# Attention values in a streaming encoder block: probabilities applied to the tokens, then to the unsplit value weights

**Profiler page.** The page is one execution under the profiler, slowest core; times in us unless marked ns, Lnnn a source line. Parts: engine busy times, 40 slices in busy tenths (PEclk is TensorE's granted clock), DMA queues, the critical chain, the costliest instruction groups (busy, mean ns, idle before and its releaser), DMA issues.

```text
span 814.6 us, 7180 instructions; the slowest of 8 cores (810.3 to 814.6 us)
## 1 busy us (share of the span) xinstructions
PE 681.9 (84%) x3086; PEld 301.6 (37%) x3086; DVE 148.6 (18%) x246; ACT 134.6 (17%) x214; POOL 10.6 (1%) x20
## 2 busy tenths in 40 slices
PE   8999999889999999999999996666666666666665
PEld 4655444433355485568633331111111111111111
DVE  4672488110311241112011000000000000000000
ACT  4672323310312322122100000000000000000000
POOL 0000000000220000000000000000000000000000
PEclk9999999999999999999999999999999999999999
DMA  8999999999999999999999999999999999999995
GB/s 253 339 345 337 335 344 345 347 330 343 343 318 339 346 344 345 331 315 344 345 342 332 344 344 345 341 334 346 340 349 335 344 342 346 334 348 341 343 340 186
DMA packets 38766, 272.09 MB, mean 334 GB/s; under 512 B 4432, under 2 KB 4688, under 8 KB 6224
## 3 DMA queue, kind: packets, MB, share of 16 engines
q1 hardware_dynamic: 38736, 271.65, 97.8%
HBM read 271.11 MB, written 0.52 MB: 333 GB/s over the span
## 4 chain that ended last, share of the span: by engine, by line
DMA 47%; PE 46%; DVE 4%; SPq 1%; ACT 1%; issue 1%; DVEq 0%; ACTq 0%
DMA raw<-w 47%; PE banks L792 23%; PE banks L836 4%; PE banks L837 4%; PE banks L838 4%; PE banks L823 2%; PE banks L825 2%; PE banks L824 2%; PE banks L798 1%; PE banks L785 1%; DVE xc L1096 1%; PE banks L682 1%; PE banks L705 0%; PE banks L731 0%; SPq L583 0%
## 5 line engine op out<-in xcount | busy, mean ns | idle before, releaser
L792 PE MATMUL banks<-raw,f_st 128*64 128x512 f32 x512 | 125.5, 612 | 72.5 <-DMA raw<-w 70.4
L792 PE MATMUL banks<-raw,h2T 128*64 128x512 f32 x512 | 119.8, 601 | 42.0 <-DMA raw<-w 36.3
L792 PE MATMUL banks<-raw,own 128*64 128x512 f32 x576 | 133.6, 599 | 6.6 <-DMA raw<-w 5.8
L792 PEld LDWEIGHTS banks<-raw,f_st 128*64 128x64 f32 x512 | 31.5, 137 | 165.1 <-DMA raw<-w 124.3
L792 PEld LDWEIGHTS banks<-raw,h2T 128*64 128x64 f32 x512 | 33.3, 136 | 122.9 <-DMA raw<-w 64.9
L1113 DVE TENSOR_TENSOR w_lo<-raw,w_hi 128x512 fp32r<-128x512 f32 x68 | 47.2, 709 | 138.8 <-ACT w_hi L899 138.1
L792 PEld LDWEIGHTS banks<-raw,own 128*64 128x64 f32 x576 | 38.5, 136 | 84.5 <-issue 72.9
L899 ACT ACTIVATE w_hi<-raw 128x512 fp32r<-128x512 f32 x68 | 41.1, 626 | 77.8 <-PE banks L838 57.2
L823 PE MATMUL banks<-all_hi,w_hi 128*128 128x512 f32 x128 | 51.9, 406 | 1.6 <-DVE w_lo L1113 1.6
L836 PE MATMUL banks<-w_hi,all_hi 128*128 128x512 f32 x128 | 50.8, 397 | 0.0
L824 PE MATMUL banks<-all_lo,w_hi 128*128 128x512 f32 x128 | 50.0, 391 | 0.0
(11 more groups left out here) (185 smaller groups left out, 409.6 us busy)
## 6 DMA issues: line engine op xcount, KB each, us to landing
raw<-w SPq DMA_DIRECT2D x251, 1024.0 KB, 25.3
xc<-xT SPq DMA_DIRECT2D x3, 1024.0 KB, 16.6
xc<-xT SPq DMA_DIRECT2D x2, 512.0 KB, 7.2
raw<-w SPq DMA_DIRECT2D x1, 768.0 KB, 14.0
own<-xoT SPq DMA_DIRECT2D x1, 640.0 KB, 19.8
x_res<-xres SPq DMA_DIRECT2D x1, 512.0 KB, 15.8
out<-y SPq DMA_DIRECT2D x2, 256.0 KB, 16.1
raw<-w SPq DMA_DIRECT2D x1, 384.0 KB, 9.4
```

Of the source, the lines that this page charges most:

```text
L792: mm = pe.matmul(acc[T * half:T * half + T, :], stationary(name, k), block_of[:, GC * s + S * half:GC * s + S * half + S], start=k == 0, s ...
```

**Old kernel.**

- median of three runs: 818.63 us (818.5 to 832.82)
- the profiled execution, its own time: 816.44 us
- its span on the slowest core: 814.6 us (cores 810.3 to 814.6)
- PE matmul busy: 681.9 us, 84%
- PE weight load busy: 301.6 us, 37%
- VectorE busy: 148.6 us, 18%
- ScalarE busy: 134.6 us, 17%
- moved by DMA: 272.09 MB, mean 334 GB/s
- chain that ended last: DMA 47%, PE 46%, VectorE 4%
- granted PE clock: 0.995 to 1.0 on all cores

**Computes.**

```python
h = _rmsnorm(x, norm1[l])
proj = jnp.einsum('bsd,de->bse', h, w_in[l])
(u_pool, c_b, c_c, c_x, q, k, v, qi, ki, wi, gate_logits) = jnp.split(proj, pts, axis=-1)
a = _multiscale_pool(u_pool, pool_w[l], pool_scale[l])
bconv = _short_conv(c_b, c_c, c_x, conv_w[l])
q, k = _rmsnorm(q, q_gain[l]), _rmsnorm(k, k_gain[l])       # per head
# indexer: score = sum_h wi * relu(qi . ki); the top-k admissible keys are kept
c = _sparse_attention(q, k, v, qi, ki, wi, topk)            # softmax(q.k) over them, times v
g = jax.nn.sigmoid(gate_logits)
merged = g0 * (a @ w_pool_out) + g1 * (bconv @ w_conv_out) + g2 * (c @ w_attn_out)
x = x + merged @ w_o
h2 = _rmsnorm(x, norm2[l])
x = x + jnp.square(jax.nn.relu(h2 @ w_ff1)) @ w_ff2
```

**Change tried.** The value projection of all tokens is removed. In its place the tokens (times the gain of the norm), kept in their high and low parts, are turned on PE by matmuls with an identity and written back in place (`x_turn`, `x_hi`, `x_lo`); the turned probabilities of all four head pairs are split into a high and a low part (`prob_hi`, `prob_lo`). Sixteen `mix` steps multiply tokens by probabilities, 12 fp32r matmuls each, which gives for each of the 512 (head, token) columns a weighted sum of tokens (`mixT`). Eight `ctx` units then multiply that in float32 by the value weights, which are no longer split and come as units of 1,024 rows by 256 columns. The order of the slots, the numbers in `LIGHT_BETWEEN` and the buffers that join the ring change with it.

```diff
-LIGHT_BETWEEN = (4, 6, 6, 6, 7, 7, 6, 6, 6, 5, 5, 4, 4) + (0, 0, 0, 2, 2, 2, 2, 4)
+LIGHT_BETWEEN = (5, 6, 6, 6, 7, 7, 7, 7, 6, 6, 6, 5, 0)
+LIGHT_AHEAD = 8
...
-    values = [[("vals", g, k // QUARTERS, k % QUARTERS) for k in range(KT)] for g in range(GROUPS_V)]
...
-    heavy = [s for h in range(1, HEADS) for s in row("k", h)] + values[0]
+    heavy = [s for h in range(1, HEADS) for s in row("k", h)]
...
-    slots += values[1][:12] + attn[0][:2] + values[1][12:]
-    slots += attn[1][:2] + attn[0][2:] + attn[1][2:]
+    slots += light[:LIGHT_AHEAD]
+    light, light_last = light[LIGHT_AHEAD:-2], light[-2:]
+    mix = [("mix", k) for k in range(KT)]
+    ctx = [[("ctx", half, p) for p in range(PAIRS)] for half in range(2)]
+    for k in range(0, MIX_HALF, 2):
+        slots += mix[k:k + 2] + light[:1]
+        light = light[1:]
+    for p in range(PAIRS):
+        slots += [mix[MIX_HALF + p], ctx[0][p]]
+    for k in range(MIX_HALF + PAIRS, KT):
+        slots += mix[k:k + 1] + light[:1]
+        light = light[1:]
+    slots += light + ctx[1] + light_last
+    slots += attn[0] + attn[1]
...
-        turned_at.append(u + 7)
-        at(pe, turned_at[p], ("prob_turn", p))
-        at(act, turned_at[p], ("prob_copy", p))
-    for p in range(PAIRS // 2):
-        u = VALUE_END[0] + 2 + p
-        at(pe, u, ("weigh", p))
-        at(act, u, ("c_take", p))
-        at(pe, u + 2, ("c_turn", p))
-        at(act, u + 2, ("c_copy", p))
-    for g in range(GROUPS_V):
-        u = VALUE_END[g]
-        at(act, u, ("v_take", (g, 0)), ("v_take", (g, 1)))
-        at(dve, u, ("v_take", (g, 2)), ("v_take", (g, 3)))
-    u = VALUE_END[-1]
-    for p in range(PAIRS // 2, PAIRS):
-        at(pe, u + 1, ("weigh", p))
-        at(act, u + 1, ("c_take", p))
-    for p in range(PAIRS // 2, PAIRS):
-        at(pe, u + p, ("c_turn", p))
-        at(act, u + p, ("c_copy", p))
+        turn_at = max(u + 7, KEY_END + 1 + p) if p < PAIRS - 1 else KEY_END + 7
+        at(pe, turn_at, ("prob_turn", p))
+        at(act, turn_at, ("prob_hi", p))
+        at(dve, turn_at, ("prob_lo", p))
+    for k in range(KT):
+        u = KEY_HALF + 1 + k // 2 if k < MIX_HALF else KEY_END + 1 + (k - MIX_HALF) // 2
+        at(pe, u, ("x_turn", 2 * k), ("x_turn", 2 * k + 1))
+        at(act, u, ("x_hi", k))
+        at(dve, u, ("x_lo", k))
+    at(act, q_turned + 1, ("ident", 0))
+    for k, u in enumerate(MIX_AT):
+        at(act if k % 2 == 0 else dve, u, ("mix_take", k))
+    at(dve, CTX_END, ("c_scale", 0))
+    at(pe, CTX_END + 1, ("c_turn", 0))
+    at(act, CTX_END + 1, ("c_copy", 0))
...
-RAWS, KEY_RAWS, MASK_RAWS, ROW_RAWS, OWN_RAWS, V_RAWS, X_RAWS = 9, 2, 1, 1, 1, 1, KT // 2
+RAWS, KEY_RAWS, MASK_RAWS, ROW_RAWS, OWN_RAWS, POOL_RAWS, X_RAWS = 9, 2, 1, 1, 1, 1, KT // 4
...
-    free += [(VALUE_END[0] + 4.0, V0, ("weighed", 0))]
-    free += [(VALUE_AT[1, 2 * i + 1] + 0.0, X0 + i, ("values", 2 * i + 1)) for i in range(X_RAWS)]
+    free += [(POOL_AT + 1.0, POOL0, ("pooled", 0))]
+    free += [(MIX_AT[4 * i + 3] + 0.0, X0 + i, ("mixed", 4 * i + 3)) for i in range(X_RAWS)]
+    free += [(CTX_AT[i // 2, PAIRS - 1] + 0.0, X0 + X_RAWS + i, ("ctx", i // 2)) for i in range(X_RAWS)]
...
-            def weigh(p):
-                o = claim(("weigh", p))
-                await_taken(pe, ("prob_turn", p))
+            def x_turn(i):
+                o = claim(("x_turn", i))
+                pe.wait_ge(ident_made, 1)
+                source = (all_hi, all_lo)[i % 2][i // 2]
                 for b in range(KB):
-                    await_taken(pe, ("v", p // 2, b))
-                for b in range(KB):
-                    for e in range(2):
-                        h = (2 * p + e) % 4
-                        mm = pe.matmul(o[T * e:T * e + T, 0:P], probs[p][:, P * b + T * e:P * b + T * e + T],
-                                       v_n[p // 2][b][:, P * h:P * h + P], start=b == 0, stop=b == KB - 1)
+                    mm = pe.matmul(o[:, P * b:P * b + P], source[:, P * b:P * b + P], ident_r[:], start=True, stop=True)
                 mm.then_inc(small_made, 1)
 
-            def c_turn(p):
-                o = claim(("c_turn", p))
-                await_taken(pe, ("weigh", p))
-                pe.transpose(o[:, 0:P], c_nat[:], ident).then_inc(small_made, 1)
+            def c_turn(_):
+                o = claim(("c_turn", 0))
+                for p in range(PAIRS):
+                    await_taken(pe, ("ctx", p))
+                for p in range(PAIRS):
+                    mm = pe.transpose(o[:, P * p:P * p + P], c_nat[:, P * p:P * p + P], ident)
+                mm.then_inc(small_made, 1)
...
-            def value_step(slot):
-                n, (_, g, i, q) = PIECE_AT[slot], SLOTS[slot]
-                k = QUARTERS * i + q
-                pe.wait_ge(lo_done, n + 1)
-                wh, wl = w_hi[n % PARTS][:], w_lo[n % PARTS][:]
+            def mix_step(k):
+                o = claim(("mix", k))
+                if k == 0:
+                    for p in range(PAIRS):
+                        await_taken(pe, ("prob_turn", p))
+                for part in range(2):
+                    await_taken(pe, ("x_turn", 2 * k + part))
                 for b in range(KB):
-                    o = claim(("v", g, b)) if k == 0 else bank_of(("v", g, b))
                     hi, lo = all_hi[k][:, P * b:P * b + P], all_lo[k][:, P * b:P * b + P]
-                    pe.matmul(o, hi, wh, start=k == 0, stop=False)
-                    pe.matmul(o, lo, wh, start=False, stop=False)
-                    mm = pe.matmul(o, hi, wl, start=False, stop=k == KT - 1)
+                    pe.matmul(o, hi, prob_hi[:, b, :], start=b == 0, stop=False)
+                    pe.matmul(o, lo, prob_hi[:, b, :], start=False, stop=False)
+                    mm = pe.matmul(o, hi, prob_lo[:, b, :], start=False, stop=b == KB - 1)
+                mm.then_inc(used, 1)
+
+            def ctx_step(unit):
+                _, half, p = unit
+                o = claim(("ctx", p)) if half == 0 else bank_of(("ctx", p))
+                if p == 0:
+                    for k in range(MIX_HALF * half + MIX_HALF - 2, MIX_HALF * half + MIX_HALF):
+                        await_taken(pe, ("mix", k))
+                await_unit(pe, unit)
+                block_of = raw_of(unit)
+                for i in range(MIX_HALF):
+                    k = MIX_HALF * half + i
+                    for e in range(2):
+                        c = P * p + T * e
+                        mm = pe.matmul(o[T * e:T * e + T, 0:P], mixT[k][:, c:c + T],
+                                       block_of[:, 2 * P * i + P * e:2 * P * i + P * e + P],
+                                       start=k == 0, stop=k == KT - 1)
...
+            def prob_high(p):
                 step = ("prob_turn", p)
                 await_small(act, step)
-                act.activation(probs[p][:], bank_of(step), ACT.Copy).then_inc(taken(step), 1)
-
-            def c_take(p):
-                step = ("weigh", p)
+                act.activation(prob_hi[:, :, P * p:P * p + P], bank_of(step).rearrange("p (b c) -> p b c", c=P),
+                               ACT.Copy).then_inc(prob_hi_done, 1)
+
+            def x_high(k):
+                step = ("x_turn", 2 * k)
                 await_small(act, step)
-                if p:
-                    await_small(act, ("c_turn", p - 1))
-                act.activation(c_nat[:], bank_of(step)[:, 0:P], ACT.Copy, scale=r_inv[:, p:p + 1]).then_inc(taken(step), 1)
-
-            def c_copy(p):
-                step = ("c_turn", p)
+                act.activation(all_hi[k][:], bank_of(step), ACT.Copy).then_inc(taken(step), 1)
+
+            def mix_take(k):
+                await_slot(act, MIX_AT[k])
+                act.activation(mixT[k][:], bank_of(("mix", k)), ACT.Copy).then_inc(taken(("mix", k)), 1)
...
+            def prob_low(p):
+                step = ("prob_turn", p)
+                dve.wait_ge(prob_hi_done, p + 1)
+                part = slice(P * p, P * p + P)
+                dve.tensor_tensor(prob_lo[:, :, part], bank_of(step).rearrange("p (b c) -> p b c", c=P),
+                                  prob_hi[:, :, part].bitcast(F32), ALU.subtract).then_inc(taken(step), 1)
+
+            def x_low(k):
+                step = ("x_turn", 2 * k + 1)
+                await_small(dve, step)
+                dve.tensor_copy(all_lo[k][:], bank_of(step)).then_inc(taken(step), 1)
+
+            def mix_take(k):
+                await_slot(dve, MIX_AT[k])
+                dve.tensor_copy(mixT[k][:], bank_of(("mix", k))).then_inc(taken(("mix", k)), 1)
+
+            def c_scale(_):
+                await_slot(dve, CTX_END)
+                for p in range(PAIRS):
+                    dve.tensor_scalar(c_nat[:, P * p:P * p + P], bank_of(("ctx", p))[:, 0:P], r_inv[:, p:p + 1], None,
+                                      ALU.mult).then_inc(taken(("ctx", p)), 1)
...
-        elif u[0] == "vals":
```

(144 more changed lines are left out.)

16 lines of the change are left out of this document (8 added, 8 removed).

**Effect.** Run time went up by 4.9%.

The kernel after takes 859.09 us (median of four runs, 858.82 to 887.2) against 818.63 us; the ratio is 1.0493, 95% interval 1.0472 to 1.0514 (disturbed runs are left out of it: the 887.2, the 832.82 and a later, fourth run of the kernel before, of 871.42 us). The profiled execution took 858.88 us, its span was 852.3 to 856.5 us by core. The transfers moved 272.11 MB, as before, but at a mean of 318 GB/s where it had been 334.

The account below looks back on a forecast made before the run. Transfers were taken to bound the whole kernel: PE's about 14 us less work becomes waiting for DMA, and at most 3 us could be won, or as much lost by the new order. Predicted 817.5 us, range 811 to 824.

Parts of the forecast that it names:

- What bounds the kernel: Whole kernel: transfers bound it, with DMA share 0.98 from 300 to 350 us and 1.00 from 600 to 700 us.
- The amount of PE work: Value projection replaced by turning, mix and context steps: PE does about 14 us less in all.
- The turning matmuls: Turning the tokens on PE: 128 added matmuls of 128 columns, put at 21 us.
- None of it lies on what sets the end ... the saved work becomes earlier waiting for DMA: Whole kernel: value weights stay eight 1 MB units, the 272 MB stay, so about 14 us saved on PE becomes waiting.
- VectorE and ScalarE don't bind: Whole kernel: neither of these two engines sets the time; no size given.
- The strongest way to slower: Before the first mix step: late last softmax stalls PE, queues dry some 20 us, 838 us; slower by over 2%: 0.05.
- At most 3 us left to win: Over some 150 us, DMA share could rise from 0.98 to 1.00: 3 us at most; new order can lose as much.

**Why the prediction was wrong.**

It forecast no change, 817.5 us with a range of 811 to 824; 859.09 was measured, 4.9% slower.

**What bounds the kernel: right as an average, wrong for the stage.** The prediction said that the transfers bound the whole kernel, from a DMA share of 0.98 to 1.00 all along. They did, before. But from 300 to 350 us PE was busy 50.00 of 50 us as well: two limits lay level there, and more PE time for each unit of weights passed made PE the limit.

**The amount of PE work: right in sign, and close.** The forecast was 14 us less in all. The turning matmuls were put at 21 us; at full clock they measured 32 groups of 0.61 us, 19.5 us. With every input zero PE is busy 676 us after and 684 before, 8 us less. Most of the difference to 14 is that the column units on the core's own tokens took 139.5 us in place of 134.2, some of them at half clock.

**The step that failed: "None of it lies on what sets the end ... the saved work becomes earlier waiting for DMA".** It compared sums over the whole kernel. What counts is how many units PE passes, and how many buffers it gives back, in the stretch. Half of the turns stand between the last keys and the first mix step, where the buffers of keys, mask, norm factors and tokens have not joined the ring yet. There PE needed 5.3 to 5.4 us for a unit that the transfers bring in 3.1. The queues ran empty (a DMA share of 0.30 from 320 to 350 us), 45 us of transfer time were lost by 420 us, and a kernel whose transfers are full everywhere else has no place to make that up.

**"VectorE and ScalarE don't bind": wrong in that stretch.** With zeros PE waited 6.5 us there for copies of turned tiles, 3.9 us for ScalarE and 2.6 for VectorE, which both did pieces of the last softmax first.

**The main cause, shown: the turns, above all by where they stand.** At full clock, which zeros in place of the inputs give, the kernel before took 818.5 us, the kernel after 836.2 and the kernel after without the turns 816.2: the change costs 17.7 us, and the turns cost 20.0 (the first two were measured on one chip, the third on another, all at a clock of 0.98 to 1.00). With the same turns but half of them moved behind the first mix steps it took 823.8 us: 12.4 of the 20.0 us go with the place (and with the PSUM banks and the order of the copies, which changed along with it), not with the amount of work. From the last key step to the first mix step it was 42.3 us with the turns there and 20.2 without, for eight units of weights in either. The turns' own work is 9.8 us of that; the rest is PE waiting in order behind copies that wait in order behind the softmax, and units at a lower clock after such waits. With real numbers the kernel took 822.8 us without the turns, beside 836.6 for the kernel before on the same chip.

**What the prediction had no term for: the clock.** It took its matmul times from rows of the kernel before at a clock of 1.00, and had nothing for a lower one. In the profiled execution of the kernel after, the granted clock was 0.92 to 0.96 as a mean by core, and 0.72 to 0.85 on the slowest between 300 and 400 us. With zeros, same instructions, the mean stayed at 0.98 to 1.00 and the time was 836.2 us: of the 40.6 us between 818.5 and 859.1, 22.9 come with the clock and 17.7 are there without it. These two times were not taken side by side, but one execution with real numbers bears them out: two of its cores ran at 0.992 and took 830.0 and 833.6 us, the other six at 0.954 to 0.960 took 852.6 to 857.0.

The clock's part does not lie between the last key step and the first mix step. That took 42.8 us at the low clock and 42.3 with zeros. PE came to it 13 us later, at 312.2 in place of 298.9 us, after 76 us at a clock of about 0.8, and lost 5 to 6 us more in the mix and context steps, which ended at 420.7 in place of 401.4.

It is not a clock that only the new kernel has. Side by side on another chip the kernel before took 833.3 us, its cores at 0.96 or at 0.995 to 1.00, and the kernel after 871.2, most of its cores at 0.92 to 0.96, a ratio of 1.045. Against the times with zeros that is 15 us for the one and 35 for the other. Without the turns it was 822.8 - 816.2 = 6.6 us, but in that run the clock was 0.96 to 0.98 from 300 to 350 us. So what a low clock costs is not one number for a kernel, and hangs on the stretches in which it falls; that it multiplies the cost of the turns is not shown. Why a core is granted the full clock in one execution and not in another was not settled. The change is not the reason, nor the chip alone: in one execution of the kernel before, four cores were at 0.996 to 0.998 and four at 0.957 to 0.963.

**The strongest way to slower was named, and its price was near, in part by luck.** It was that PE stands idle before the first mix step for a late softmax and the queues run dry for some 20 us, giving 838 us, at a chance of 0.05. With zeros 836.2 us was measured, and the queues did run dry there. But PE hardly stood for the softmax itself (1.6 us with half of the turns moved): it was busy with turns, waited for their copies and ran units at half clock, and during the eight mix steps that pass no unit the transfers were nearly full (a DMA share of 0.99 from 341 to 366 us). The turns, which made the hole, were not part of it, and its price lacked the clock.

**At most 3 us left to win: borne out.** Without the turns, at full clock, 818.5 - 816.2 = 2.3 us were won.

**The order of the light units** was changed too (denser among the early keys). With eight of them moved to the mix steps the kernel took 854.1 us, and the hole at 300 us stayed at a share of 0.38. What the order is worth by itself stays open; that run was beside a kernel before of 836.6 us, and the kernel after was not run on that chip with real numbers.

**What to carry to other kernels.**

In a kernel that streams weights through a ring, do not ask whether total work falls: ask, stretch by stretch, how long the engine takes for each unit it passes, against the time in which one arrives, and how many buffers are free just there. Work for which buffers must wait belongs behind the point that frees them. And keep long in-order helpers (a turn and its copy back) out of the stretch in which another chain on the same engines ends a wait: each pays for the other's waits.

**What the runs showed of the hardware.**

- The granted TensorE clock of an eight-core kernel is not a constant of the program. The kernel before ran at 0.995 to 1.00 in its profiled execution (816.4 us), at 0.92 to 0.97 on a second occasion (836.6 us) and at 0.96 to 1.00 on a third (833.3 us). In the kernel after it went from 1.00 to 0.81 within 2 to 3 us at 236 us on all eight cores, with PE busy 25.2 of the 26 us before it (the kernel before was as busy from 210 to 236 us and kept 1.00), and came back to 1.00 at about 395 us, amid the first context steps; on two cores it was at 0.84 again from 410 to 500 us. The Trainium skill, page "TensorE: Matmul & The Clock Gate", section "Seeing it yourself", tells of a peak-current limiter that holds a die at 13/16 (81.2%) of the clock under dense matmuls on three or more of its cores. The 0.81 agrees. That sustained matmuls on all cores are held there does not agree with the kernel before, with PE busy 84% of the time at 0.995 to 1.00.
- Cores of one die do not always share the clock. In one execution of the kernel after, cores 4 and 5 had a mean of 0.992, cores 6 and 7 of the same die 0.956 and 0.960; in another, cores 2 and 3 had 0.990 and 0.993, cores 0 and 1 0.919 and 0.923.
- The data bear on it: with zeros these kernels ran at 0.98 to 1.00 in all ten runs, which agrees with that section, and the kernel before, on one chip, took 818.5 us with zeros and 836.6 with real numbers. So zeros are a way to part the cost of the clock from the cost of the order: 836.2 against 859.1 and 871.2 us.
- After short waits the granted clock fell lower still, also with zeros: a mean of 0.56 from 311 to 318 us, column units of 3.61 us (1.2 GHz) in place of 1.87 (2.4 GHz), behind 10 us in which PE was busy 6.98 us.
